# Projections and gated delta rule of a hybrid decoder step, as two stages or as one

## What was changed

`phase_project` is empty; `phase_gdn` does the work of both. A step k handles tile k (inverse, output, state), the front of tile k+1 and the projections of tile k+2. Every level of the inverse has two q, k, v chunks of eight matmuls beside it, and the products for z, the gates and the latents stand between the steps of the output. q, k, v, z stay in SBUF; only the latents go to DRAM. The convolution is done in three parts between levels 3 and 6. The levels from 1 up compute only the half of the columns that can be non-zero, and W is zeroed by POOL. The loops over tiles are unrolled. The sigmoid of z (exp, add, reciprocal, product) becomes one silu on ACT; sums of squares are taken by `accum_out` on ACT, and three copies move from DVE to ACT. The sample state is loaded over the q, k, v weights after their last use. PSUM is eight banks: two for the projections, six for the delta rule.

```diff
 def phase_project(nc, d):
-    with ExitStack() as st, Semaphores(nc) as s:
...
+    pass
 def phase_gdn(nc, d):
...
+        STEPS = range(-2, TP + 2)
...
             @block.tensor
+                def qkv(p, m):
+                    n = m // 4
+                    bank = (psA, psB, psA)[n]
+                    if m == 0:
+                        pe.wait_ge(uT_ready, 2 * p + 2)
+                    if m == 8:
+                        pe.wait_ge(qkv_out, 3 * p + 1)
...
+                    for k in range(KD):
+                        i = pe.matmul(bank[:, m % 4 * P:(m % 4 + 1) * P], wq[:, k, m * P:(m + 1) * P], uT[:, k],
+                                      start=(k == 0), stop=(k == KD - 1))
+                    if m % 4 == 3:
+                        i.then_inc(qkv_done, 1)
...
+                def below(t, l):
...
+                    pe.wait_ge(pool_C, done(t, l))
+                    pe.wait_ge(dve_T, done(t, l - 1))
+                    heads(lambda h: off[:, HALF * h:HALF * h + HALF].rearrange("p (b n) -> p b n", n=1 << l),
+                          lambda h: CT[:, l % 3, h], lambda h: even(T(h), l)).then_inc(pe_w, 1)
+                def inverse(t, l):
...
+                    pe.wait_ge(dve_TT, done(t, l - 1))
+                    pe.wait_ge(act_W, copied(t, l))
+                    heads(lambda h: psX[:, 0, h].rearrange("p (b n) -> p b n", n=1 << l),
+                          TT, lambda h: even(Wm[:, l % 2, h], l))
+                    heads(lambda h: psX[:, 1, h].rearrange("p (b n) -> p b n", n=1 << l),
+                          lambda h: Wm[:, l % 2, h], lambda h: odd(TT(h), l)).then_inc(pe_x, 1)
...
+                for k in STEPS:
+                    t, f, p = tile(k), tile(k + 1), tile(k + 2)
...
+                    if t is not None:
+                        first(t)
+                    if f is not None:
+                        raw(f)
+                    if p is not None:
+                        turn_u(p, 0)
+                        turn_u(p, 1)
+                    for l in range(1, LV):
+                        if l == 3 and f is not None:
+                            sums(f)
+                        if l == 4 and f is not None:
+                            rows(f)
+                        if l == 5 and f is not None:
+                            turned_qk(f)
+                        if l == 6 and f is not None:
+                            turned_kb(f)
+                        if t is not None:
+                            below(t, l)
+                        if p is not None:
+                            qkv(p, 2 * l - 2)
+                        if t is not None:
+                            inverse(t, l)
+                        if p is not None:
+                            qkv(p, 2 * l - 1)
+                    if k >= 1:
+                        tail(k - 1)
+                    if t is not None:
+                        turned_w(t)
+                    if p is not None:
+                        nat(p, 0, 0, 5)
+                    if t is not None and t < TP:
+                        v_new(t)
+                    if p is not None:
+                        nat(p, 0, 5, 8)
+                    if f is not None:
+                        grams(f)
+                    if t is not None and t < TP:
+                        out(t)
+                    if p is not None:
+                        nat(p, 1, 0, 8)
+                        nat(p, 2, 0, 3)
+                    if t is not None and t < TP:
+                        state(t)
+                    if t == TP:
+                        sample_core(t)
+                    if p is not None:
+                        nat(p, 2, 3, 8)
...
             @block.scalar
+                def level(t, l):
...
+                    act.wait_ge(pool_zeroed, copied(t, l))
+                    act.wait_ge(pe_w, done(t, l))
+                    act.copy(all_heads(Wm[:, l % 2], l, 0), psW[:].rearrange("p h n -> p (h n)")[:, 0:H * HALF]
+                             .rearrange("p (b n) -> p b n", n=1 << l)).then_inc(act_W, 1)
...
             @block.vector
+                def taps(n, into, tap):
+                    for j in range(4):
+                        for k in range(4 * n, 4 * n + 4):
+                            if j == 0:
+                                i = dve.tensor_scalar(into(k), tap(k, 0), cw[:, k, 0:1], None, ALU.mult)
+                            else:
+                                i = dve.scalar_tensor_tensor(into(k), tap(k, j), cw[:, k, j:j + 1], into(k),
+                                                             ALU.mult, ALU.add)
+                        if j < 3:
+                            dve.drain()
+                    i.then_inc(conv_done, 1)
...
                 def level(t, l):
...
+                    dve.wait_ge(pe_x, copied(t, l))
+                    dve.drain()
+                    for b, ready_b in ((0, dve_T), (1, dve_TT)):
+                        own = all_heads(X[:, b], l, b)
+                        off = psX[:, b].rearrange("p h n -> p (h n)").rearrange("p (b n) -> p b n", n=1 << l)
+                        dve.tensor_tensor(own, own, off, ALU.subtract).then_inc(ready_b, 1)
...
+                        level(t, 3)
+                    if f is not None:
+                        normed(f)
+                    if p is not None:
+                        conv(p, 0)
+                    if t is not None:
+                        level(t, 4)
+                    if f is not None:
+                        decay_in(f)
+                    if p is not None:
+                        conv(p, 1)
+                    if t is not None:
+                        level(t, 5)
+                    if f is not None:
+                        turned(f)
+                    if t is not None:
+                        level(t, 6)
+                    if f is not None:
+                        decay_out(f)
+                    if p is not None:
+                        conv(p, 2)
```

More of the change, by code:

```diff
@@ L346, in phase_gdn @@
         W4 = [P, H, P]
-        HH = H // 2
+        HALF = P // 2
+        LR = LW + RO
+        wn = c.sb("p1_wn", [P, KD, NW])
+        wq = c.sb("p1_wq", [P, KD, CC * P])
+        g_bc = c.sb("p1_g", [P, D])
+        cw = c.sb("p1_cw", [P, CC, 4])
+        xb = c.sb("p1_x", [P, D])
+        ss = c.sb("p1_ss", [P, 1])
+        un = c.sb("p1_un", [P, D])
+        uT = c.sb("p1_uT", [P, KD, P])
+        lat = c.sb("p1_lat", [P, LR])
+        qx = c.sb("p1_qx", [P, CC, P + 3])
+        sc = c.sb("p1_sc", [P, CC, SB, 3])
         ident = c.sb("p2_ident", [P, P])
@@ L402, in phase_gdn @@
         oT = c.sb("p2_oT", W4)
-        bank = [c.ps(f"p2_bank{n}", W4) for n in range(8)]
-        def T(h):
-            return X[:, h // HH, 0, h % HH]
-        def TT(h):
-            return X[:, h // HH, 1, h % HH]
+        over = wq[:].rearrange("p k n -> p (k n)")
+        Ss = over[:, 0:SB * H * P].rearrange("p (b h n) -> p b h n", b=SB, h=H)
+        kdb = over[:, SB * H * P:(SB + 1) * H * P].rearrange("p (h n) -> p h n", h=H)
+        vnT = over[:, (SB + 1) * H * P:(SB + 2) * H * P].rearrange("p (h n) -> p h n", h=H)
+        qs = qx[:].rearrange("p c n -> p (c n)")[:, 0:CC * SB * (ST + 3)].rearrange("p (c b n) -> p c b n", c=CC, b=SB)
+        psA = c.ps("p1_psA", [P, 512])
+        psB = c.ps("p1_psB", [P, 512])
+        psW = c.ps("p2_psW", W4)
+        psX = c.ps("p2_psX", [P, 2, H, HALF])
+        psV = c.ps("p2_psV", W4)
+        psQ = c.ps("p2_psQ", W4)
+        psK = c.ps("p2_psK", W4)
+        psR = c.ps("p2_psR", W4)
+        p_consts_in = s.sem("p1_consts_in")
+        wn_in = [s.sem(f"p1_wn_in{n}") for n in range(2)]
+        wq_in = [s.sem(f"p1_wq_in{n}") for n in range(3)]
+        conv_state_in = s.sem("p1_conv_state_in")
+        x_in = s.sem("p1_x_in")
+        rs_ready = s.sem("p1_rs_ready")
+        u_ready = s.sem("p1_u_ready")
+        u_turned = s.sem("p1_u_turned")
+        uT_ready = s.sem("p1_uT_ready")
+        nat_done = s.sem("p1_nat_done")
+        nat_out = s.sem("p1_nat_out")
+        nat_stored = s.sem("p1_nat_stored")
+        qkv_done = s.sem("p1_qkv_done")
+        qkv_out = s.sem("p1_qkv_out")
+        conv_done = s.sem("p1_conv_done")
+        y_ready = s.sem("p1_y_ready")
+        z_ready = s.sem("p1_z_ready")
+        tails_ready = s.sem("p1_tails_ready")
+        tails_stored = s.sem("p1_tails_stored")
         consts_in = s.sem("p2_consts_in")
         state_in = s.sem("p2_state_in")
-        tile_in = [s.sem(f"p2_tile_in{u}") for u in range(2)]
         out_stored = s.sem("p2_out_stored")
@@ L457, in phase_gdn @@
         pool_gate = s.sem("p2_pool_gate")
-        w_done = [s.sem(f"p2_w_done{a}") for a in range(2)]
-        X_ready = [s.sem(f"p2_X_ready{a}") for a in range(2)]
-        C_ready = s.sem("p2_C_ready")
-        x_done = [s.sem(f"p2_x_done{a}") for a in range(2)]
-        W_ready = [s.sem(f"p2_W_ready{a}") for a in range(2)]
+        pool_C = s.sem("p2_pool_C")
```

(294 more changed lines are left out.)

834 lines of the change are left out of this document (299 added, 535 removed).

## What the kernel has to compute

```python
u = rmsnorm(h, g_mix)                       # 1024 wide
proj = u @ w_in                             # q,k,v (1536), z (512), b, a (4+4), c_q, c_kv (256+256), k_r (64)
qkv = silu(short_conv(qkv_pre, conv_w))     # 4 taps along the tokens
q, k = l2norm(q) * 128**-0.5, l2norm(k)     # 4 heads of 128
beta = sigmoid(b); g = -exp(a_log) * softplus(a + dt_bias)
# per chunk: gc = cumsum(g), decay = exp(gc_i - gc_j) for i >= j
m = I + strict_lower((k*beta) @ k.T * decay)
u, w = inv(m) @ (v*beta), inv(m) @ (k*beta*exp(gc))
v_new = u - w @ S
o = (q*exp(gc)) @ S + lower(q @ k.T * decay) @ v_new
S = S*exp(g_last) + (k*exp(g_last - gc)).T @ v_new
o = rmsnorm(o, gdn_norm) * silu(z)
# then: latent attention, output projection, mixture of experts, per-layer embeddings
```

## The kernel as it stood

| | us |
|---|---|
| Time, median of 3 | 2931.16 |
| The profiled execution's own time | 2929.05 |
| Its span | 2927.2 |
| PE busy in the span | 2510.6 (86%) |
| DVE busy | 889.0 (30%) |
| ACT busy | 588.7 (20%) |
| POOL busy | 722.8 (25%) |
| First instruction of the stage after `phase_gdn` | 847.8 |
| PE busy in the first 900 us | 729.05 |
| DVE busy in the first 900 us | 426.67 |
| DMA issue of the latents' load that follows | 847.83 |

### One profiled run, no edit

The page is one execution under the profiler, slowest core; times in us unless marked ns, Lnnn a source line. Parts: engine busy times, 40 slices in busy tenths (PEclk is TensorE's granted clock), DMA queues, the critical chain, the costliest instruction groups (busy, mean ns, idle before and its releaser), DMA issues. The chain is left out here.

```text
span 2927.2 us, 43259 instructions
## 1 busy us (share of the span) xinstructions
PE 2510.6 (86%) x15383; PEld 1823.8 (62%) x15383; DVE 889.0 (30%) x2593; ACT 588.7 (20%) x1087; POOL 722.8 (25%) x683
## 2 busy tenths in 40 slices
PE   7999958888837778898599949999999999999597
PEld 5888747777834344554244437777777777777243
DVE  2333356676323233333132331111111111111122
ACT  1222033233102222221022211111111111111233
POOL 0000023332133444543023222222222222222000
PEclk9999978888758899999799969999999999999799
DMA  4111121100048999997422149999999999999111
GB/s 195 52 51 44 38 97 34 36 22 18 12 160 272 315 307 300 324 309 248 173 65 79 43 162 279 286 312 304 297 298 299 313 297 290 307 307 306 47 64 47
DMA packets 340003, 542.07 MB, mean 185 GB/s; under 512 B 36322, under 2 KB 275234, under 8 KB 338724
## 3 DMA queue, kind: packets, MB, share of 16 engines
q1 hardware_dynamic: 279796, 400.32, 40.6%
q0 software_dynamic: 41648, 121.28, 15.9%
q10 hardware_dynamic: 18432, 18.88, 2.0%
HBM read 461.19 MB, written 79.18 MB: 185 GB/s over the span
## 5 line engine op out<-in xcount | busy, mean ns | idle before, releaser
L2469 PE MATMUL p_pG<-p_xT,kept_wg 128*128 128x128 f32 (+2 forms) x2080 | 289.6, 298 | 0.0
L2469 PE MATMUL p_pU<-p_xT,kept_wu 128*128 128x128 f32 (+2 forms) x2080 | 287.5, 296 | 0.0
L2469 PEld LDWEIGHTS p_pG<-p_xT,kept_wg 128*128 128x128 f32 x2080 | 281.2, 192 | 0.4 <-issue 0.4
L2469 PEld LDWEIGHTS p_pU<-p_xT,kept_wu 128*128 128x128 f32 x2080 | 280.6, 191 | 0.0
L2477 PE MATMUL p_pY<-kept_wd,p_hT 128*128 128x512 f32 x520 | 240.5, 605 | 18.4 <-DVE p_hT L2690 18.2
L2443 POOL DMA_INDIRECT p_xg<-scratch_n,p_rows x105 | 100.3, 955 | 455.5 <-DVE p_rows L2669 229.2
L324 PE MATMUL p_pQ<-p_uT,p_wq 128*128 128x128 f32 x1728 | 194.8, 275 | 0.0
L324 PEld LDWEIGHTS p_pQ<-p_uT,p_wq 128*128 128x128 f32 x1728 | 193.7, 192 | 0.0
L2690 DVE TENSOR_TENSOR p_hT<-p_sg,p_pU 128x384 f32<-128x384 f32 (+2 forms) x65 | 31.1, 478 | 511.9 <-PE p_pU L2469 511.9
L2650 ACT ACTIVATE p_y<-p_pY,p_w_a 128x1024 f32<-128x1024 f32 x65 | 72.5, 1115 | 539.0 <-PE p_pY L2477 539.0
L2477 PEld LDWEIGHTS p_pY<-kept_wd,p_hT 128*128 128x128 f32 x520 | 93.4, 189 | 122.3 <-issue 93.3
(11 more groups left out here) (464 smaller groups left out, 3767.1 us busy)
## 6 DMA issues: line engine op xcount, KB each, us to landing
kept_wg<-in_w_gate SPq DMA_DIRECT2D x65, 1024.0 KB, 9.0
kept_wu<-in_w_up SPq DMA_DIRECT2D x65, 1024.0 KB, 10.1
kept_wd<-in_w_down SPq DMA_DIRECT2D x65, 1024.0 KB, 8.9
at_kt<-in_cacheT SPq DMA_DIRECT2D x320, 160.0 KB
at_vt<-in_cache SPq DMA_DIRECT2D x320, 128.0 KB
at_kt<-in_cacheT ACTq DMA_DIRECT2D x64, 160.0 KB
p_x<-in_x SPq DMA_DIRECT2D x18, 512.0 KB, 5.4
at_vt<-in_cache ACTq DMA_DIRECT2D x64, 128.0 KB
```

The source lines that it names most:

```text
L2469: i = pe.matmul(ps[:, m, 0:n], w[:, u, k, m * P:(m + 1) * P], xT[:, u, k, 0:n], start=(k == 0), stop=(k == KD - 1))
```

## Measured

The edit saved 3.6% of the run time.

The changed kernel takes 2821.21 us (median of 8 runs, 2815.72 to 2825.07) against 2928.49 us for the kernel before (8 runs). The ratio is 0.9635, interval 0.9621 to 0.9649: 107 us less.

What follows compares the result with a forecast made beforehand. TensorE bounds the projections, the chain of levels the delta rule. Start 28, filling 36 and 44, seven steps 532, tile 7 45, sample tile 80, end 5 make 770 us against 848, so 2931 - 78 = 2853 us, range 2812 to 2893.

Steps and rivals of the forecast that it cites:

- the small ones: Terms beside the seven full steps: 28 us start, 36 and 44 filling steps, 45 tile 7, 80 sample tile, 5 end.
- PE work of a merged step, forecast 68 us: Merged stage, each full step: 36 us of projections plus 32 us of delta rule at full clock, 68 us of PE.
- VectorE's work, read as 46 us a step: Merged step: VectorE has about 18 + 28 us of work, below PE.
- Half the columns bring PE nothing: Levels of the inverse: halving columns saves PE nothing; busy 0.119 us per 72-column matmul, 0.113 per 128-column one.
- The allowance of 8 us a step: Full merged steps: convolution thirds ahead of levels 4 and 5 cost PE 2 to 3 us each; 8 added, 76 total.
- The start and the two steps that fill the pipeline: Start of merged stage: 28 us until the q, k, v weights are there, then filling steps of 36 and 44 us.
- Tile 7: Step of tile 7, after the seven full steps of the merged stage: 45 us.
- the sample tile: Last tile of the merged stage: 80 us; before the change, about 80 us at half clock.
- the end: End of the merged stage, after the sample tile: 5 us.
- The stages behind, forecast as unchanged: Stages after the merged one: start 78 us earlier, themselves unchanged, so 2931 - 78 = 2853 us.
- The delta rule "bound by its chain", 25 us at the join and 25 in the first front: Kernel before: chain of levels binds the delta rule, 259.87 us PE busy in 315; about 25 us each at join and front.
- The risk named, waits in the merged chain that keep the granted clock at 0.86,: Full merged steps: PE gaps hold the clock, step 88 us, seven cost 84 more, about 2937 us; chance of slower 0.03.

## Afterwards

### Why the prediction was right

The forecast was 78 us faster (2853 us, range 2812 to 2893). The change made the kernel 107 us faster: 2821.2 us against 2928.5, ratio 0.9635. The direction and the mechanism held. One term of the sum was 39 us too large and the small ones together 14 us too small. Some 8 us more of the gap to 2821 us lie outside the merged stage: the kernel before is 2.7 us faster by 8 runs than by the 3 that the forecast started from, and the rest stands behind the stage.

- **Main cause.** In the delta rule's stage TensorE waited for a chain of small steps: each level of the inverse is a product, a copy by ScalarE, two products and a subtraction by VectorE, one after the other. The merged stage handles in one step the delta rule of one tile and the projections of a later one. It puts projection matmuls into the chain's waits, so TensorE is idle less and its granted clock stays up. Up to the sample tile, the last of nine, 103.2 us were saved over the same 4328 matmul records: 62.7 us less idle time (110.8 to 48.1) and 40.5 us less busy time (647.1 to 606.6), at a mean granted clock of 0.96 instead of 0.91 of 2.4 GHz. Of the idle time, 37.9 us had lain at the join of the stages and the first front, and about 30 in the chain; 5 us were given back at the start.
- **That it is the interleaving and not the edits** was shown by moving the projections and the convolution behind the state update in the same merged stage, with all other edits kept: 2982.9 us, 1.8% slower than before. Up to the sample tile that order had 36.6 us more idle time than the changed kernel and 121.1 us more busy time for the same records, so most of the loss was clock. Moving only the q, k, v chunks and their convolution out of the levels gave 2945.8 us. So of 162 us, 125 hang on the chunks beside the levels. That the edits bring nothing on top of the interleaving is not shown: no run interleaved without them.
- **That the clock is a cause of its own** was shown by adding 36 unread matmuls a step to that serial order: 2907.3 us, 75.6 us faster. The delta-rule part of a step went from 54 us at a clock of 0.62 to 42 us at 1.00. The Trainium skill, "TensorE: Matmul & The Clock Gate", section "What's actually happening", says that "the default state is throttled, and activity releases the throttle"; these two runs agree. In the kernel before, 20 unread matmuls a tile raised the clock of the delta rule's stage from 0.85 to 0.95, and the kernel took 2925.6 us against 2929.9: there the clock paid for the added work and little more.
- **PE work of a merged step, forecast 68 us:** right. 475.2 us busy in seven steps is 67.9 us. The forecast took the delta rule's busy time at full clock beside 36 us of projections, and the seven steps ran at 0.99. It counted seven tiles in 315 us; by the mean of 43.4 us a tile they are 7.3, which gives 31 us for the delta rule instead of 32 and 67 in all. VectorE's work, read as 46 us a step, was 35.6 (249.1 / 7); the sum did not use it.
- **Half the columns bring PE nothing:** right. A matmul record takes 0.11 us from start to start with 64 or 128 columns.
- **The allowance of 8 us a step, the term that was mis-sized:** VectorE's convolution ahead of levels 4 and 5 was to cost PE 2 to 3 us each time, and 8 us a step were added in all. These waits cost 12.0 us in seven steps, 1.7 a step for both, since the q, k, v chunks beside these levels cover part of VectorE's delay. All idle time is 2.6 us a step (18.2 / 7), so a step took 70.5 us and not 76: 39 us less over seven. The start and the two steps that fill the pipeline were forecast at 108 us and took 108.5. Tile 7, with no projections left to put beside it, took 52.8 us instead of 45, at a clock of 0.64; the sample tile took 83.3 instead of 80, the end 7.7 instead of 5. The next stage starts at 745.7 us, 24 before the forecast 770. The stages behind, forecast as unchanged, took 3.3 us less in the profiled executions.
- **The delta rule "bound by its chain", 25 us at the join and 25 in the first front:** the stretch was there, 49.1 us with 37.9 us of it idle. In the chain itself idle time was 54.4 us of 346.8. At the granted 0.85 the busy 292.4 us hold some 44 us that full clock would save (an estimate, 292.4 x 0.15), so the clock weighed nearly as much as the waits.
- **The risk named, waits in the merged chain that keep the granted clock at 0.86,** did not come. It was priced at 84 us by stretching all 76 us of a step; the 8 us of waiting do not stretch, so 77 us follow from the same figures. With the projections behind the state update the clock of a step did fall, to 0.78, and the gain turned into a loss of 55 us.

Not separated by a run of its own: the removal of the join and of the trip through DRAM, which is read from the 37.9 us of idle time in the trace alone, and the shorter operations of VectorE and ScalarE.

### What to carry to other kernels

When a stage alternates short matmuls with short waits, count its loss twice: the idle time, and the busy time stretched by the clock, estimated as busy x (1 - PEclk). Here that gave 44 us, and 40.5 us of busy time went. Fill the waits with matmuls that another stage owes, a little beside each link of the chain; the same work in one block behind the chain made this kernel 1.8% slower than separate stages. A few unread matmuls are a cheap test of whether the clock is part of the loss. Read the granted clock and the time together: in one kernel they brought 75.6 us, in the other 4, though the clock rose in both.

### What was not expected of the hardware

With all projections behind the state update, no one wait of PE in the full steps was over 2.1 us, yet the delta-rule part ran at 0.62 of full clock, though it followed 37 us of unbroken projection matmuls at 1.00. Before, the same kind of chain without projections between had 0.85. In the merged stage without interleaving, eight matmul records of 64 columns took 1.73 us from start to start, against 0.84 in the changed kernel, with waits of some 0.6 us between the groups. So this order was worse than leaving them apart: up to the sample tile, 80.7 us more busy time (727.8 against 647.1) outweighed 26 us less idle time. Why the clock fell further there than in the separate stage is open.
